# End of attention in an encoder layer: when the first residual sum of a pair comes, which buffers the first MLP rows use, and when the last gated rows are loaded

**Trace summary.** One profiled execution on the slowest core, in us unless ns is written; L12 is line 12 of the kernel. 1 busy time (PEld: TensorE's weight loads), 2 busy tenths in 40 slices (PEclk: granted clock), 3 DMA queues, 4 the chain that ended last, 5 costly groups with the idle time before them and its releaser, 6 DMA issues.

```text
span 2224.2 us, 45438 instructions; the slowest of 8 cores (2210.3 to 2224.2 us)
## 1 busy us (share of the span) xinstructions
PE 2097.1 (94%) x16801; PEld 1133.7 (51%) x16801; DVE 1017.3 (46%) x1959; ACT 1184.3 (53%) x2217; POOL 213.2 (10%) x297
## 2 busy tenths in 40 slices
PE   3999999999899999999897789999999999999998
PEld 1565665665556656656454434444444444444444
DVE  2555555555556665664645343333333333333332
ACT  2566666565788889878687622323232323233222
POOL 2222222222101111110000000000000000000000
PEclk8999999999999999999899889999999999999999
DMA  9522222221535556542274742312131223121301
GB/s 283 144 86 82 96 89 88 87 96 63 96 91 106 96 115 115 105 94 62 72 162 102 147 104 63 86 48 86 48 86 48 85 48 86 48 86 48 81 22 58
DMA packets 139141, 200.58 MB, mean 90 GB/s; under 512 B 77281, under 2 KB 98098, under 8 KB 138034
## 3 DMA queue, kind: packets, MB, share of 16 engines
q1 hardware_dynamic: 98082, 162.02, 23.6%
q0 software_dynamic: 40848, 35.66, 11.7%
HBM read 164.28 MB, written 60.49 MB: 101 GB/s over the span
## 4 chain that ended last, share of the span: by engine, by line
PE 86%; DMA 5%; DVE 3%; ACT 2%; issue 2%; SPq 1%; POOL 0%; DVEq 0%; ACTq 0%; POOLq 0%
PE ps L984 21%; PE ps L971 20%; PE ps L756 13%; PE ps L958 10%; PE ps L1002 6%; PE ps L873 5%; PE ps L747 3%; DMA s_wst<-win 2%; ACT s_PT L1031 1%; PE ps L907 1%; PE ps L736 1%; PE ps L1007 1%; PE ps L774 1%; DMA s_fT<-s_fxn 1%; DMA s_oc<-gsc 1%
## 5 line engine op out<-in xcount | busy, mean ns | idle before, releaser
L1031 ACT ACTIVATE s_PT<-ps,s_k_btab 128x1024 bf16<-128x1024 f32 (+1 forms) x544 | 568.1, 1086 | 122.5 <-PE ps L1002 98.8
L971 PE MATMUL ps<-s_fT,s_Wup 128*128 128x512 bf16 (+1 forms) x2304 | 456.9, 360 | 3.2 <-ACT s_rst L1187 1.4
L984 PE MATMUL ps<-s_Wdn,s_upT 128*128 128x512 bf16 (+1 forms) x2112 | 457.3, 379 | 0.0
L958 PE MATMUL ps<-s_KV,s_PT 128*128 128x130 bf16 x4224 | 340.6, 224 | 21.9 <-DVE s_accS L1482 18.0
L756 PE MATMUL ps<-s_Win,s_hT 128*128 128x512 bf16 (+1 forms) x1320 | 320.2, 386 | 16.9 <-POOL s_Win L1591 16.9
L971 PEld LDWEIGHTS ps<-s_fT,s_Wup 128*128 128x128 bf16 x2304 | 209.6, 98 | 247.4 <-issue 7.5
L984 PEld LDWEIGHTS ps<-s_Wdn,s_upT 128*128 128x128 bf16 (+1 forms) x2112 | 207.3, 98 | 248.2
L958 PEld LDWEIGHTS ps<-s_KV,s_PT 128*128 128x128 bf16 x4224 | 251.2, 99 | 127.1 <-issue 121.6
L1187 ACT ACTIVATE s_rst<-ps 128x512 f32<-128x512 f32 (+1 forms) x288 | 158.6, 555 | 294.4 <-PE ps L971 290.2
L1538 DVE TENSOR_TENSOR s_upT<-s_rst 128x512 bf16<-128x512 f32 (+1 forms) x288 | 182.8, 640 | 251.7 <-ACT s_rst L1187 250.7
L1002 PE MATMUL ps<-s_qT,s_KV 64*128 64x256 bf16 (+1 forms) x2176 | 214.9, 276 | 16.7 <-ACT s_PT L1031 14.2
(11 more groups left out here) (181 smaller groups left out, 1909.0 us busy)
## 6 DMA issues: line engine op xcount, KB each, us to landing
s_xin<-xp SPq DMA_DIRECT2D x32, 512.0 KB, 3.3
s_x1r<-x1s SPq DMA_DIRECT2D x32, 512.0 KB, 5.2
s_xres<-x1s SPq DMA_DIRECT2D x32, 512.0 KB, 5.0
yp<-s_yf SPq DMA_DIRECT2D x32, 512.0 KB, 2.9
s_wst<-win SPq DMA_DIRECT2D x5, 2048.0 KB, 24.1
s_xre<-xp SPq DMA_DIRECT2D x19, 512.0 KB, 3.9
x1s<-s_xre SPq DMA_DIRECT2D x19, 512.0 KB, 3.4
kp<-s_kf SPq DMA_DIRECT2D x32, 256.0 KB, 2.7
```

The lines of the kernel that those rows point to most:

```text
L958: ins = pe.matmul(bank[6 + qt][:, s * VW:(s + 1) * VW], lhsT=pt[:, s, q0:q0 + 128], rhs=Vat(h, 2 * m + t), start=m == 0 and t == 0 and s == 0,
L971: ins = pe.matmul(bank[b][:, 0:ntk], lhsT=Wup[:, kc, c_ * 128:(c_ + 1) * 128], rhs=fT[gp % 2][:, kc, 0:ntk], start=kc == 0, stop=kc == 7, ...
L984: ins = pe.matmul(bank[b][0:nt, :], lhsT=upT[:, c_, kk * 128:kk * 128 + nt], rhs=Wdn[c_ // 8][:, c_ % 8, n * 512:(n + 1) * 512], start=c_ ...
L1031: act.activation(out=PT[n % NPT][:, :, 0:w], in_=ps[:, 2 + 2 * sl:4 + 2 * sl, 0:w], func=AF.Exp, bias=C["btab"][:, bi:bi + 1])._wait_ge(S[ ...
```

**Starting point.**

| what | value |
|---|---|
| time, median of 3 | 2225.51 us (lowest 2222.12) |
| span of the profiled execution, slowest core | 2224.2 us |
| spans of the 8 cores | 2210.3 to 2224.2 us |
| PE busy over the span | 94% |
| ACT, DVE busy over the span | 53%, 46% |
| chain that ended last, by engine | PE 86%, DMA 5%, DVE 3%, ACT 2%, issue 2% |
| PE busy tenths, slices 21 to 26 of 40 (55.6 us each) | 9 7 7 8 9 9 |
| granted clock in the same slices, tenths | 9 8 8 9 9 9 |

**Computes.**

```python
h = rms(x, g_pre_mix)
z = h @ w_in
S_new, o_g = gla_scan(S0, qg, kg, vg, gg)                # gated linear attention
o_g = rms(o_g, g_gla_out) * jax.nn.silu(rg)              # the "gated rows"
ob = lax.map(lambda a: diff_attend(a[0], kd, vd, a[1], k_pos, lam, slopes), (qb, pb))
o_d = rms(o_d, g_subln) * (1.0 - lam_init)
o = jnp.concatenate([o_g.reshape(B, T, W_V_G), o_d.reshape(B, T, W_V_D)], axis=-1).astype(x.dtype)
x = x + rms(o @ w_out, g_post_mix)                       # the residual sum
f = rms(x, g_pre_ffn)                                    # the MLP rows
f = jnp.square(jax.nn.relu(f @ w_ff_up)) @ w_ff_down
x = x + rms(f, g_post_ffn)
```

**Modification.** The residual sum of a pair's first tile moves from behind the third quarter of the second tile's W1 to behind the first quarter; this is so for all pairs that are worked between attention steps. The first four MLP rows use two row buffers in turn: `fxn` for rows 0 and 2, a new `fxo`, laid where the query buffer `qT0` was, for rows 1 and 3. The sum of squares of these rows writes its unused result into `rst1` instead of `fxn`. The single count of finished transposes, `ftd`, becomes two, one for even and one for odd rows. The gated rows of the last two tiles are loaded at step `end0 + 14`, and no longer behind the last attention step.

```diff
 def place_rows(w, p, q):
-    k = [e[0:3] for e in w].index(("W1", q, 2)) + 1
+    k = [e[0:3] for e in w].index(("W1", q, 0)) + 1
     w.insert(k, ("WC", p, 0, True, 0.0))
...
         at_step(end0 + 15 + 11 * i, ("FT", t))
+    at_step(end0 + 14, ("GL", TILES[-2]), ("GL", TILES[-1]))
...
     p, q = TILES[-2:]
-    tl += [("GL", p, 0, True, 0.0), ("GL", q, 0, True, 0.0)]
...
     PT = [at("PT%d" % i, [128, 2, 512]) for i in range(NPT)]
+    fxo_at = cur[0]
     qT = [at("qT%d" % i, [128, 2, 4, 128]) for i in range(2)]
...
+    fxo = at("fxo", [128, 1024], where=fxo_at)
+
+    def transposed(eng, n):
+
+        eng.wait_ge(S["ftd0"], 16 * ((n + 1) // 2))
+        if n >= 2:
+            eng.wait_ge(S["ftd1"], 16 * (n // 2))
+
+    def fx(i):
+        return fxo if i in (1, 3) else fxn
...
                 if c_ == 0:
-                    pe.wait_ge(S["ftd"], 16 * (FFN_POS[tiles[-1]] + 1))
+                    transposed(pe, FFN_POS[tiles[-1]] + 1)
...
                 if i == 0:
                     act.wait_ge(S["adone"], 1)
-                else:
-                    act.wait_ge(S["ftd"], 16 * i)
                 if i >= 4:
+                    transposed(act, i)
                     act.wait_ge(S["fxn"], i - 3)
-                act.activation(out=fxn[0:nt, :], in_=x1r[0:nt, :], func=AF.Square, scale=ISQ_D,
+                junk = fxn[:, :] if i >= 4 else rst[1][:, :].bitcast(BF16)
+                act.activation(out=junk[0:nt, :], in_=x1r[0:nt, :], func=AF.Square, scale=ISQ_D,
                                accum_out=stat[i % 4][0:nt, 0:1])._wait_ge(S["x1l"], 16 * (i + 1)).then_inc(S["fss"], 1)
...
                     dve.wait_ge(S["gpf"], 16)
-                dve.scalar_tensor_tensor(fxn[0:nt, :], x1r[0:nt, :], sf[0:nt, 1:2], gpre[0:nt, :], ALU.mult,
+                if i == 1:
+                    dve.wait_ge(S["sc"], group_last[NG - 2] + 1)
+                if i in (2, 3):
+                    dve.wait_ge(S["ftd%d" % (i % 2)], 16)
+                dve.scalar_tensor_tensor(fx(i)[0:nt, :], x1r[0:nt, :], sf[0:nt, 1:2], gpre[0:nt, :], ALU.mult,
                                          ALU.mult)._wait_ge(S["fr"], i + 1).then_inc(S["fxn"], 1)
...
                 sp.dma_start_transpose(out=fT[gp % 2][:, :, q * 128:q * 128 + ntok(o)],
-                                       in_=fxn[0:ntok(o), :]).then_inc(S["ftd"], 16)
+                                       in_=fx(i)[0:ntok(o), :]).then_inc(S["ftd%d" % (i % 2)], 16)
```

More of the change, by code:

```diff
@@ L440 @@
     + ["ks0", "ks1", "vs0", "vs1", "sadd", "sexp", "sacc", "szero", "adone", "se", "scrw", "scrr", "sfs", "gst", "gpst", "qm"]
-    + ["x1l", "fss", "fln", "fr", "fxn", "ftd", "gpo", "gpf", "u", "xl", "dss", "dsum", "dln", "dr", "dy", "yst"]
+    + ["x1l", "fss", "fln", "fr", "fxn", "ftd0", "ftd1", "gpo", "gpf", "u", "xl", "dss", "dsum", "dln", "dr", "dy", "yst"]
     + ["wup%d" % k for k in range(8)] + ["wdn%d" % k for k in range(4)]
```

**Forecast.** No engine was taken to be full at the end of attention; three waits made up most of PE's missing 33 us. Removing them (about 22 us) plus 5 us of clock gave 2225.5 - 27 = 2198 us, range 2188 to 2213.

**Effect.** Change in run time: -1.2%.

The changed kernel took 2197.68 us (median of 4 runs, 2195.06 to 2199.18), against 2225.09 us before. The ratio is 0.9878, with a 95% interval of 0.9865 to 0.9891: 27.4 us less, by the medians. Some runs on this chip show a much lower clock on one or both dies; all ratios and all times of the experiments leave them out (the 2225.09 us hold one such run and are 2224.66 us without it), and the experiments are compared by the ratio to the kernel before on the same chip rather than by medians.

What follows compares the result with a forecast made beforehand.

Steps and rivals of the forecast that it cites:

- the three gains: End of attention: 8 us for the residual buffer, 6 for `fxn` and 7.7 for gated rows, summed to about 22 us.
- nothing is gained outside the last group: Other pairs, before the last group: the earlier sum was said to move nothing that PE waits for.
- The first wait: Residual buffer, four tiles before the end: PE waits 9.2 us for a copy; most expected to go, 8 us.
- The second wait: `fxn`: sum of squares and exponentials wait for the 15.33 us transpose, PE loses 8.4 us; 6 us counted as gain.
- the order on SP: Strongest way to a slower result: early gated-row load holds back row loads and transposes, old waits return longer, about 2235 us.
- The third wait: Gated-row load of 11.75 us, issued after the last attention step: started a group earlier it is in time, gaining 7.7 us.
- The clock: End of attention: PE without gaps should get a higher clock, 13.6 us at most, 5 us counted.

**Why the prediction was right in its time, and where its steps missed.**

The forecast was 2198 us and the kernel took 2197.68 us, 27.4 us less than before. The total was met, but two steps of the argument did not hold, and they went opposite ways: that the three gains are independent of each other, and that nothing is gained outside the last group.

**What caused the outcome.** The change removes or shortens three waits of the matmul engine (PE) at the end of attention, and putting any one of its three parts back brought a long wait back. The profile of before had waits of 9.2, 8.4 and 7.7 us there; after the change the longest is 3.0 us, and the waits of PE from 1180 to 1310 us fell from 31.5 to 12.3 us (mean of eight cores). From the first MLP row's sum of squares to the first MLP column the time went from 95.8 to 81.6 us, and from there to the end from 935.0 to 924.3 us.

**The first wait, for the one residual buffer (forecast 8 us).** The size was right where the other parts of the change are present: the second of the four heads that the last attention group works one after another took 32.3 us before, 24.9 us after, and 31.8 us with the sum put back. The reason was right too. The store of the sum took 11.55 us behind the weight loads and took 4.49 us once it was issued ahead of them (1195.22 us, the loads at 1198.38 us). The Trainium skill, "DMA: Bandwidth & Descriptors", section "Issuing engines are not separate DMA queues", says that transfers issued from different engines run on the same 16 DMA engines and interleave; the trace agrees, since the median store of this size landed in 3.4 us in the kernel before, and this one, issued 1.5 us behind four weight loads from GpSimd (1203.52 and 1202.05 us), in 11.55 us.

**The step that failed: that the three gains simply add.** The prediction took the earlier sum for a gain by itself. With the early sum alone the kernel took 2231.8 us, a ratio of 1.0029 (1.0013 to 1.0045): 6 us slower than before. Left out of the full change one at a time, the three parts cost 8 us (the sum), 21 us (the row buffers) and 12 us (the gated rows), some 40 us in all for a gain of 27; so they are not independent. SP goes through one list. The store of the early sum now comes ahead of the first transpose of an MLP row, and SP may issue the next residual load only when the store has landed, so the transpose went out at 1200.97 us, after the weight loads, and took 15.80 us; before the change it went out at 1197.57 us, ahead of them. With a single row buffer the next row's sum of squares must wait for that transpose on ACT (15.12 us), all exponentials stand behind it, and PE idled 16.3 us where it had idled 9.2 us for the copy. The early sum is worth its 7 us in the last group only because the same change gives the rows a second buffer and the sum of squares its own scratch.

**The second wait, for the transpose (forecast 6 us).** In the third head the forecast held: 30.6 us before and 23.9 us after, 24 us in every kernel with the row buffers and 30.6 to 30.9 in every one without, so 6.7 us. But the buffers do more than that. In the changed kernel the first transpose is as late as with the early sum alone: SP began to issue it at 1202.27 us and took 9.71 us to do so. No engine waits for it to land, since the second row is written to the other buffer; only the load of the next MLP row, behind it in SP's list, is late, and PE waits 1.64 and 2.98 us for the exponentials behind such loads. With one row buffer put back the second head took 42.6 us instead of 24.9, and the kernel 2222.1 us, a ratio of 0.9971: of the gain of 1.22 per cent, 0.93 hung on the buffers. The term was mis-sized in the presence of the early sum, 6 us and a share of the clock against about 21 us. Without the early sum it is about right: with the gated rows early and the sum late, adding the buffers took the ratio from 0.9950 to 0.9915, about 8 us, known to some 6 us only. The forecast had listed the order on SP as the way to a slower kernel, but blamed the early load of gated rows for it. That load alone costs SP 0.80 us, leaves the stretch from the first MLP row to the first MLP column at 95.3 us and gives a ratio of 0.995. There is something in it all the same: behind the weight loads the issue of the transpose held SP for 7.5 to 11.1 us where the gated rows had been issued just ahead of it, and for 1.6 to 4.5 us where they had not. The price was small, 24.9 against 24.2 us in the second head of the last group.

**The third wait, for the gated rows (forecast 7.7 us and a share of the clock).** From the first MLP column to the end every kernel with the early load took 924.3 to 925.3 us and every one without it 935.0 to 935.3 us: 10 to 11 us in all, of which 8.0 us is the wait (mean of the eight cores before, 7.7 in the slowest) and about 3 us the slower matmuls behind it.

**The clock (forecast 5 us).** The granted clock from 1180 to 1310 us rose from 0.86 to 0.96 in the slowest core of each profile, and from 0.86 to 0.91 before to 0.96 to 1.00 after over the cores. From the first MLP row to the end the mean core gained 24.9 us, and over the same stretch the waits of PE shrank by 19.3 us (34.5 to 15.2), so 5.6 us are left for the clock and what little else there is. This is a remainder; no run changed the clock by itself. The trace agrees: the low stretches lie behind the waits, 0.79 from 1300 to 1320 us after the wait of 7.7 us, and once that wait is gone the same column work runs at 1.00.

**The step that was missed: the other pairs.** The prediction said that the earlier sum in the pairs before the last group moves nothing that PE waits for. From about 920 to 1070 us the kernels with the early sum in all pairs took 145.1 us, all four of them, and those without it 148.3 to 148.4 us. Of these 3.3 us 2.5 lie at one place, in the two heads behind it (7.8 and 5.3 us before, 6.4 and 4.2 after), the rest at two others. Before the change the sum, 1.28 us of DVE, came at that place just behind the end of a head, among the operations on the accumulator and ahead of those that free a PSUM bank for PE. The two timelines on core 1, first of DVE and PE in the kernel before:

```profile
974.11 0.69 DVE L1499 TENSOR_TENSOR s_accS<-s_accS,s_est 128x512 f32<-128x512 f32 x1
974.71 1.28 DVE L1415 SCALAR_TENSOR_TENSOR s_xre<-s_yt,s_wstat,s_xre 128x1024 f32<-128x1024 f32 x1
976.16 0.70 DVE L1399 BATCH_NORM_STATS2 s_bnst<-ps 128x6 f32<-128x512 f32 x1 [0.17 <-DVE s_xre L1415]
976.77 0.67 DVE L1400 TENSOR_TENSOR s_yt<-ps,s_gpm 128x512 f32<-128x512 f32 x1
...
977.80 0.60 PE L907 MATMUL ps<-s_vsb,s_psb 128*64 128x258 bf16 x4 [1.94 <-DVE s_yt L1400]
```

and in the changed kernel:

```profile
957.46 1.29 DVE L1427 SCALAR_TENSOR_TENSOR s_xre<-s_yt,s_wstat,s_xre 128x1024 f32<-128x1024 f32 x1 [0.38 <-ACT s_wstat L1144]
...
964.09 0.69 DVE L1511 TENSOR_TENSOR s_accS<-s_accS,s_est 128x512 f32<-128x512 f32 x1
964.69 0.70 DVE L1411 BATCH_NORM_STATS2 s_bnst<-ps 128x6 f32<-128x512 f32 x1
965.30 0.68 DVE L1412 TENSOR_TENSOR s_yt<-ps,s_gpm 128x512 f32<-128x512 f32 x1
...
966.34 0.60 PE L919 MATMUL ps<-s_vsb,s_psb 128*64 128x258 bf16 x4 [0.50 <-DVE s_yt L1412]
```

Measured from the end of the head (972.19 and 962.17 us), the sum is begun 7 us earlier, in a stretch where DVE is otherwise idle, and PE waits 0.50 us instead of 1.94. The busy time of the short stretches behind shows a lower clock behind the longer wait (window, length, PE, PEld, DVE, ACT, POOL, granted clock, DMA share, GB/s; the kernel before and then the changed one):

```profile
978.00:985.00 7.00, 7.00 (x68) 4.07 (x67) 4.91 (x13) 4.42 (x6) 3.52 (x5) 0.76 0.58 136
```

```profile
966.00:973.00 7.00, 6.42 (x72) 3.79 (x72) 5.61 (x14) 5.33 (x8) 3.53 (x5) 1.00 0.37 75
```

The clock is 0.76 against 1.00. This mechanism is read from the traces; that it hangs on the early sum in the earlier pairs is shown by the kernel that has it in the last two pairs only, where the stretch takes 147.8 us.

**The account.** 3.3 us in the earlier pairs, 7.4 and 6.7 us in the second and third head of the last group, 0.4 in the fourth and 10.7 from the first MLP column to the end are 28.5 us, against 30.7 us between the mean spans of the two profiles (2217.9 and 2187.2 us). The rest lies ahead of 920 us. There one more head took 11.4 us with the early sum in all pairs and 11.7 us without; beyond these 0.3 us the means of the eight kernels (918.1 to 921.8 us) show no clear order by what was changed in them, so I put it down to chance.

**What to carry to other kernels.**

Where one engine issues all transfers from one list, price a transfer that is moved earlier together with everything that it steps in front of: here the early store, and the wait for its landing, pushed a transpose behind 2 MB of weight loads, and the part that looked best by itself was a loss of 0.3 per cent until the consumer of that transpose had a second buffer. Parts of a change that meet in one queue should be tried alone and left out one by one, since the two disagree exactly where they depend on each other. When work moves "in all pairs", look at each place where it comes to stand; a DVE operation of 1.28 us in the wrong spot cost 2.5 us.

**What the runs showed of the hardware.**

How long the issue of a transposing DMA held SP depended on what had been issued ahead of it. The first transpose of an MLP row held SP for 1.3 to 1.7 us where it went out ahead of four weight loads of 512 KB (three kernels, eight cores each), for 1.6 to 4.5 us where it went out behind them (two kernels: the early sum alone, and the full change with the gated rows late), and for 7.5 to 11.1 us where the two small loads of gated rows stood between (three kernels, the changed one among them). It did not land later for it: 15.44 us after its start with the gated rows ahead of it and 15.80 us without, in the slowest cores of two kernels that differ in them alone (both with the early sum and one row buffer). So a long issue delays what stands behind it in the issuing engine's list more than the transfer itself; why it takes so long stays open. The Trainium skill, "Perfetto Trace Analysis", section "DMA Instruction — HWDGE (DVE, Sync)", says that such an instruction's row spans the making of its descriptors and not the movement of data; the trace agrees, as with the one row buffer the row of 9.83 us began at 1200.70 us and the data landed 15.44 us after that start.

The timing of attention is repeatable to a degree that made the small terms legible: for 43 of the 63 stretches from the end of one head to the end of the next, the medians of the eight cores agree within 0.05 us in all eight kernels, while the start of a run moved them all by some microseconds.
